# A hybrid decoder step: decay tiles by Abs and Exp on ScalarE, and the conv's leading tap there too

## The chip, the cores and the metric

The kernel runs on the 8 cores of one Trainium2 chip. A core has five engines that work side by side and meet through semaphores: TensorE (PE, matmul), VectorE (DVE), ScalarE (ACT), GpSimd (POOL) and SyncE (SP, here the issuer of most DMAs). The metric is the time on the device, in microseconds, of the slowest core. All cores run the same program on their own data.

## The reference, cut to what matters

One decoder layer is applied to a prompt of 1024 tokens and to 8 samples of 4 new tokens. Its first branch is a gated delta net, and the change touches how its keys, values and decays are made:

```python
qkv_a = silu(causal_dwconv(h @ w_in[:, :QKV_A], history, conv_a))   # 4 taps along time
k_a = l2norm(k_a);  beta = sigmoid(b_a);  g = -exp(a_log) * softplus(a_a + dt_bias)
gc = cumsum(g)                                                     # in a chunk
decay = where(i >= j, exp(gc[i] - gc[j]), 0)                       # (chunk, chunk) per head
m = where(i > j, (k_a * beta) @ k_a.T * decay, 0)
t_mat = inverse(eye + m)                                           # triangular
u, w = t_mat @ (v_a * beta), t_mat @ (k_a * beta * exp(gc))
```

With all g negative, gc falls along time, so for i >= j the exponent is -|gc[i] - gc[j]|. A second branch (differential attention with keys kb and values vb), a gate, an output projection and a feed-forward block with its own conv follow.

## The kernel before

Core c takes 128 prompt tokens and one sample as its own. For the delta net and the attention it also needs the keys and values of every token ahead of them, so each core first makes these for the whole sequence. This is the **prefix stage** (`prefix_stage`, up to about 320 us). The mixer (the recurrence over 8 tiles of 128 rows and one of 4), the attention and the feed-forward block follow.

The prefix stage works channel block by channel block: `ba` (beta and g for all heads), four keys `ka0` to `ka3` of the first branch, `kb0`, four values `va0` to `va3`, `kb1` to `kb3`, and `vb0` to `vb3`. A block is 128 channels by 1032 tokens, made in three thirds of 344 tokens. A third is 8 chunks of the model dimension times three products (L274 to L276), since weights and input are split in a rounded part (`high`, ScalarE, L748) and a rest (`low`, GpSimd, L664). Weights come in by SyncE (L510), one block at a time, as `low` sets their buffers free.

A `ka` or `va` block is evacuated by ScalarE from PSUM into `raw` (L784 to L786). VectorE then copies the sample's history into it (L942), multiplies by the leading tap (L943), and adds three taps (L945). ScalarE applies silu (`ska`, `sva`). A key is squared (L719), summed over channels by TensorE (`nka`, L580), rooted by ScalarE (L825), inverted by VectorE (L951), and scaled by GpSimd (L684); kb is normed the same way (`nkb`). A value is transposed by TensorE (`tva`, L644) and evacuated by ScalarE with beta as the scale (L872).

The decays come in the loops of va0 to va3, two row tiles `t` in each. GpSimd makes `gp` (L698), a masked copy of g; TensorE multiplies it by ones, which leaves gc[j] in every row of a PSUM bank (`row`, L610). VectorE subtracts gc[i] and takes the smaller of the difference and its negative (`neg`, L1007 and L1008). ScalarE makes the exponential (`es`, L858; for the last tiles also the `er` rows, L855) and sets the bank free. GpSimd multiplies by beta and a mask (`esl`, L705; L704 for the last tiles). TensorE makes the key products `kk` (L618), VectorE multiplies them by `esl` (`m`, L1018), and ScalarE's queue issues the store of `m` to DRAM (`mo`, L863). `row`, `kk`, `tva` and others share two PSUM banks in turn (`tp`), so each waits until the one before has been emptied.

When all eight `m` are stored, SyncE loads their 32x32 diagonal blocks (`load_blocks`, L497); VectorE inverts them row by row (`inv`, L1029 and L1030), with the reciprocals of kb1 and kb2 between; SyncE stores the inverses (L534, L536) and loads them in another layout (L505); and ScalarE and VectorE copy them into the mixer's tiles (L1379, L1413).

The order on each engine is a list that `prefix_orders` makes from due times, one unit for each block: `on(step, engine=time)`. An engine works strictly in that order. In the list of before, ScalarE has `va0 mo0 mo1 high8 sva0 es2 es3 va1 mo2 mo3 tva0 high9 sva1 es4 es5 va2`; VectorE has `nka3 neg0 neg1 nkb0 m0 m1 va0 neg2 neg3 m2 m3 va1 neg4 neg5 m4 m5 va2`; GpSimd has `gp2 gp3 low8 nkb0 esl2 esl3 gp4 gp5 low9`; TensorE has `va0/2 va1/0 row2 row3 va1/1 kk2 kk3 va1/2 tva0 va2/0 row4 row5 va2/1 kk4 kk5`.

## Time and profile before

| | |
|---|---|
| median of 3 runs | 697.65 us (696.81 to 697.79) |
| profiled execution | 696.76 us; its slowest core, core 3, spans 695.2 us |
| spans of the 8 cores | 687.0 to 695.2 us, mean granted clock 0.946 to 0.953 |
| TensorE matmul busy | 613.1 us (88%) |
| VectorE busy | 388.1 us (56%) |
| ScalarE busy | 227.9 us (33%) |
| GpSimd busy | 119.7 us (17%) |

The rows below are from core 3. L12 is line 12 of the kernel before. Times are in microseconds from the start of the span, unless marked ns. A timeline row has the start, the length, the engine, the line, the operation, what it writes and reads with shapes, how often, and in brackets the time in which the engine was idle before and what ended it. SPq and ACTq are an engine's queue of DMA issues. Matmul rows overlap, as the array is pipelined, and products in full fp32 appear twice in the counts.

### The profile page before, as it was taken

Reading aid. Unit: us, or ns where it says so; the run is one execution under the profiler, and the core shown is the slowest. Engines: PE = TensorE matmul, PEld = TensorE weight load, DVE = VectorE, ACT = ScalarE, POOL = GpSimd, SP = SyncE. Lnnn points to the kernel's source line nnn. Section 1 sums busy time; section 2 is a strip of 40 time slices with the busy share of each in tenths; the row PEclk is TensorE's granted clock in tenths of the full one; section 3 lists DMA queues with packets and bytes.
Section 4 is the critical chain, followed back from the end, with each engine's and each line's share of the span. In section 5 each row is a group of like instructions: output and inputs, shape, how many; then the busy total and the mean of one; then the engine's idle time right before and its main releaser. Section 6 shows DMA issues by size and latency. Waiting matters only on the chain.

```text
span 695.2 us, 12312 instructions; the slowest of 8 cores (687.0 to 695.2 us)
## 1 busy us (share of the span) xinstructions
PE 613.1 (88%) x4249; PEld 561.8 (81%) x4249; DVE 388.1 (56%) x618; ACT 227.9 (33%) x499; POOL 119.7 (17%) x77
## 2 busy tenths in 40 slices
PE   1889897786889996996989899996898989999998
PEld 0589796685889995995979899973558989999998
DVE  0685599777554489973444443216654436666600
ACT  2634464533554522313344221110344013222200
POOL 0244132358454112412000001010000000000000
PEclk9979999797999998999999999976999999999999
DMA  7711021012110502388962233760000867888881
GB/s 181 188 61 32 30 91 47 0 37 91 61 61 32 153 31 64 99 240 170 318 243 70 85 92 92 235 254 33 1 1 1 271 219 265 278 292 286 266 293 53
DMA packets 49462, 92.39 MB, mean 133 GB/s; under 512 B 19773, under 2 KB 29549, under 8 KB 48890
## 3 DMA queue, kind: packets, MB, share of 16 engines
q1 hardware_dynamic: 43178, 86.09, 39.1%
q10 hardware_dynamic: 5904, 4.47, 2.0%
q0 software_dynamic: 320, 1.05, 0.4%
q8 instruction: 35, 0.57, 0.3%
q14 instruction: 25, 0.20, 0.1%
HBM read 81.71 MB, written 9.89 MB: 132 GB/s over the span
## 4 chain that ended last, share of the span: by engine, by line
PE 55%; DVE 22%; issue 8%; ACT 6%; DMA 5%; SPq 2%; POOL 1%; DVEq 0%; ACTq 0%; POOLq 0%
PE banks L268 28%; DVE px_acc L945 4%; DVE px_sq L951 3%; PE banks L274 2%; PE banks L275 2%; PE banks L276 2%; PE banks L1643 2%; DMA xT<-in_xT 2%; DVE px_term L1029 2%; PE banks L1314 1%; DVE hx L922 1%; DVE px_acc L943 1%; PE banks L1621 1%; DMA inverses<-px_mblk 1%; PE banks L1270 1%
## 5 line engine op out<-in xcount | busy, mean ns | idle before, releaser
L274 PE MATMUL banks<-k_hH,px_hi 128*128 128x344 f32 x384 | 131.6, 343 | 0.9 <-POOL px_lo L664 0.9
L275 PE MATMUL banks<-k_hL,px_hi 128*128 128x344 f32 x384 | 124.4, 324 | 0.0
L276 PE MATMUL banks<-k_hH,px_lo 128*128 128x344 f32 x384 | 123.9, 323 | 0.0
L268 PE MATMUL banks<-ff_hf,ring 128*128 128x134 f32 x704 | 82.8, 281 | 2.3 <-DVE ff_hf L2016 2.3
L268 PEld LDWEIGHTS banks<-ff_hf,ring 128*128 128x128 f32 x704 | 82.6, 192 | 2.4 <-issue 2.4
L274 PEld LDWEIGHTS banks<-k_hH,px_hi 128*128 128x128 f32 x384 | 74.3, 194 | 3.7 <-issue 3.0
L275 PEld LDWEIGHTS banks<-k_hL,px_hi 128*128 128x128 f32 x384 | 74.0, 193 | 2.6 <-issue 2.0
L276 PEld LDWEIGHTS banks<-k_hH,px_lo 128*128 128x128 f32 x384 | 73.8, 192 | 0.0
L268 PE MATMUL banks<-k_hw,ring 128*128 128x134 f32 (+1 forms) x448 | 57.1, 283 | 4.7 <-ACT mr_rawq L1333 4.7
L664 POOL TENSOR_TENSOR px_lo<-k_raw_w,px_hi 128x1024 fp32r<-128x1024 f32 x16 | 45.3, 2829 | 80.6 <-ACT px_hi L748 80.4
L268 PEld LDWEIGHTS banks<-k_hw,ring 128*128 128x128 f32 x448 | 54.6, 194 | 5.2 <-issue 5.2
L951 DVE RECIPROCAL px_sq<-px_sq 128x1032 f32<-128x1032 f32 x8 | 52.8, 6601 | 7.7 <-ACT px_sq L825 7.1
L945 DVE SCALAR_TENSOR_TENSOR px_acc<-px_raw,k_taps_a,px_acc 128x1031 f32<-128x1031 f32 x24 | 39.9, 1662 | 2.6
L268 PE MATMUL banks<-ff_u,ring 128*128 128x134 f32 x352 | 40.5, 277 | 0.0
L268 PEld LDWEIGHTS banks<-ff_u,ring 128*128 128x128 f32 x352 | 40.4, 189 | 0.0
L2030 DVE SCALAR_TENSOR_TENSOR ff_acc<-ff_raw,k_taps_f,ff_acc 128x134 f32<-128x134 f32 x88 | 31.5, 358 | 9.2
L1029 DVE TENSOR_TENSOR px_term<-px_inv,px_mblk 128x1 f32<-128x1 f32 (+30 forms) x31 | 31.9, 1029 | 7.9 <-DMA px_mblk<-m_rows 5.0
L580 PE MATMUL banks<-px_sq,k_const 128*128 128x344 f32 x48 | 18.9, 539 | 15.3 <-ACT px_sq L719 8.8
L595 PE MATMUL banks<-x_sq,k_const 128*128 128x344 f32 x48 | 16.7, 516 | 15.6 <-ACT x_sq L726 15.6
L595 PEld LDWEIGHTS banks<-x_sq,k_const 128*128 128x128 f32 x48 | 10.4, 220 | 21.4 <-issue 17.7
L580 PEld LDWEIGHTS banks<-px_sq,k_const 128*128 128x128 f32 x48 | 10.3, 224 | 20.1 <-issue 17.7
L1991 ACT ACTIVATE ff_acc<-ff_acc 128x134 f32<-128x134 f32 x22 | 6.9, 315 | 46.5 <-DVEq L2031 46.5
(328 smaller groups left out, 1010.7 us busy)
## 6 DMA issues: line engine op xcount, KB each, us to landing
ring<-in_w_win SPq DMA_DIRECT2D x88, 512.0 KB, 5.0
k_raw_w<-in_w_pre SPq DMA_DIRECT2D x17, 512.0 KB, 3.6
ring<-in_w_down SPq DMA_DIRECT2D x16, 512.0 KB, 4.8
xT<-in_xT SPq DMA_DIRECT2D x3, 1376.0 KB, 14.4
ring<-in_w_down SPq DMA_DIRECT2D x8, 384.0 KB, 4.2
keys<-px_kst SPq DMA_DIRECT2D x4, 516.0 KB, 2.7
at_kT<-keys SPq DMA_DIRECT2D x1, 2064.0 KB, 9.8
m_rows<-px_m ACTq DMA_DIRECT2D x8, 256.0 KB, 2.3
```

The source lines that it names most:

```text
L268: ins = pe.matmul(out, k.ring[r][:, c * P:c * P + P], act(a), start=first and n == 0, stop=last and n == len(chunks) - 1)
L274: pe.matmul(out, w[0], a[0], start=start, stop=False)
L275: pe.matmul(out, w[0], a[1], start=False, stop=False)
L276: return pe.matmul(out, w[1], a[0], start=False, stop=stop)
L580: ins = pe.matmul(pj[u][:, b, 0:BW], k.c("ones" if q[:2] == "ka" else "ones64"), sq[sqs[q] % 2][:, b * BW:(b + 1) * BW], start=True, stop= ...
L595: ins = pe.matmul(pj[1][:, b, 0:BW], k.c("ones"), x_sq[:, c, thirds(b)], start=(c == 0), stop=(c == KC - 1))
L664: pool.tensor_tensor(lo[i % 2][:, :], k.raw_w[i % 2][:, :], hi[i % 2][:, :].bitcast(F32), ALU.subtract).then_inc(lo_ready, 1)
L945: ins = dve.scalar_tensor_tensor(A[:, 0:OUT], R[:, t:t + OUT], tap(t), A[:, 0:OUT], ALU.mult, ALU.add)
L951: dve.reciprocal(sq[q % 2][:, :], sq[q % 2][:, :]).then_inc(inverted, 1)
L1029: link(dve.tensor_tensor(term[:, 0:i, 0:i], above, repeat(mblk[:, i, 0:i], i), ALU.mult))
L1643: pe.matmul(out, qz[m][:, h * OWN:h * OWN + OWN], kT[:, h, c0:c0 + 512], start=True, stop=False)
L2030: link(dve.scalar_tensor_tensor(A, R[:, part, t:t + WN], tap(t), A, ALU.mult, ALU.add))
```

## The change

ScalarE makes the distance tile itself: four activations Abs with bias -gc[i], one for each head, read the bank that `row` left and write `es`; the bank is then free, and one Exp with scale -1 works in place. `neg` and its tiles go (their room stays reserved), a small tile `minus` of -gc is made once in `gc`, and `esl` waits for `es` by a semaphore of its own. The due time of `es` is 0.45 instead of 0.5, so ScalarE's list now has `va0 mo0 mo1 high8 es2 es3 sva0 va1`: each pair ahead of the `sva` of its loop. In the conv, ScalarE copies the history and multiplies by the leading tap right after the evacuation, with the waits for `acc` that VectorE had; VectorE begins at the second tap. The other engines' lists stay the same but for `neg`.

```diff
@@ -324,8 +324,7 @@
         n = first + t // 2
         on(f"gp{t}", pool=n + 0.0)
         on(f"row{t}", pe=n + third)
-        on(f"neg{t}", dve=n + 0.42)
-        on(f"es{t}", act=n + 0.5)
+        on(f"es{t}", act=n + 0.45)
         on(f"esl{t}", pool=n + 0.6)
         on(f"kk{t}", pe=n + 2 * third)
         on(f"m{t}", dve=n + 0.8)
@@ -386,9 +385,9 @@
      rows_sb) = (sem(n) for n in (
          "eps_set", "ones_in", "const_in", "wmix_in", "table_in", "bias_rows_out", "x_squared", "x_summed", "x_rooted", "x_scaled", "x_high", "win", "small_done", "lam_e", "rows_sb"))
     (hi_ready, lo_ready, zeroed, ba_ready, chain, gate_act, g_ready, exps_done, conv_in, conv_done, silu_done, squared, inverted, normed,
-     gp_ready, negd_ready, esl_ready, m_done, vs_ready, m_in, blk_ready, blk_out, pchain) = (sem(n) for n in (
+     gp_ready, es_ready, esl_ready, m_done, vs_ready, m_in, blk_ready, blk_out, pchain) = (sem(n) for n in (
          "hi", "lo", "zeroed", "ba", "chain", "gate_act", "g", "exps", "conv_in", "conv", "silu", "squared", "inverted", "normed",
-         "gp", "negd", "esl", "m", "vs", "m_in", "blk", "blk_out", "pchain"))
+         "gp", "es", "esl", "m", "vs", "m_in", "blk", "blk_out", "pchain"))
     sb = k.area("px", k.m_conv, M_END)
     raw = [sb(f"raw{u}", [P, RAW]) for u in range(2)]
     acc = [sb(f"acc{u}", [P, RAW]) for u in range(2)]
@@ -400,10 +399,11 @@
     m_term = sb.at[0]
 
     early = k.area("pxe", k.m_results, k.m_sig)
-    gp, negd, es, esl = ([sb(n + "0", [P, W]), early(n + "1", [P, W])] for n in ("gp", "negd", "es", "esl"))
+    gp, _, es, esl = ([sb(n + "0", [P, W]), early(n + "1", [P, W])] for n in ("gp", "room", "es", "esl"))
     ba = sb("ba", [P, NT, 2 * H])
     vs = [sb(f"vs{u}", [P, H, QN]) for u in range(2)]
     th, aa, mod = (sb(n, [P, NT, H]) for n in ("th", "aa", "mod"))
+    minus = sb("minus", [P, NT * H])
     hi, lo = ([k.put(f"px_{s}{u}", [P, KC * P], k.m_wsplit + (2 * i + u) * KC * P * 4, F32R) for u in range(2)] for i, s in enumerate(("hi", "lo")))
 
     k.packed = [k.put(f"packed{n}", [P, BLK, BLK], k.m_results + n * 4 * BLK * BLK) for n in range(2)]
@@ -698,8 +698,7 @@
                     pool.tensor_tensor(v(gp[u]), repeat(k.c("triu", n)[:, 0:n], H), over(gamma(k.g, t), n), ALU.mult).then_inc(gp_ready, 1)
                     link(pool.tensor_tensor(v(esl[u]), repeat(k.c("neglow", n)[:, 0:n], H), over(gamma(k.beta, t), n), ALU.mult))
                 else:
-                    b, q = tp_use[f"row{t}"][0]
-                    pool.wait_ge(tp_free[b], q + 1)
+                    pool.wait_ge(es_ready, t + 1)
                     if t >= PT - 2:
                         link(pool.tensor_tensor(hd(k.esq[0:n, t - PT + 2, 0:H * n]), v(es[u]), repeat(k.c("triu", n)[:, 0:n], H), ALU.mult))
                     pool.tensor_tensor(v(esl[u]), v(esl[u]), v(es[u]), ALU.mult).then_inc(esl_ready, 1)
@@ -783,9 +782,16 @@
                     grp = pj[u][:, 2, T - 2 * BW - 8:T - 2 * BW].rearrange("p (g c) -> p g c", g=2)[:, :, 1:TA]
                     act.activation(k.last_a[:, ch, :].rearrange("p (g c) -> p g c", g=2), grp, ACT.Copy)
                     evacuate(raw[a % 2][:, TA - 1:TA - 1 + SEQ], pj[u])
+                    act.activation(raw[a % 2][:, S0:S0 + TA - 1], k.hist_a[:, ch, :], ACT.Copy)
                     act.activation(raw[a % 2][:, S0 + TA - 1:RAW], tail, ACT.Copy).then_inc(slot_free[u], 1)
+                    if a >= 2 and convs[a - 2][:2] == "ka":
+                        act.wait_ge(silu_done, a - 1)
+                    elif a >= 2:
+                        b0, q0 = tp_use["t" + convs[a - 2]][-1]
+                        act.wait_ge(tp_done[b0], q0 + 1)
+                        act.wait_ge(vs_ready, a - 2 - H + 1)
                     act.wait_ge(slot_free[u], n + 1)
-                    act.sem_inc(conv_in, 1)
+                    act.activation(acc[a % 2][:, 0:OUT], raw[a % 2][:, 0:OUT], ACT.Copy, scale=k.taps_a[:, ch, 0:1]).then_inc(conv_in, 1)
                 elif s[:2] == "kb":
                     h = idx(s)
                     if h >= 2:
@@ -849,13 +855,18 @@
                 t = idx(s)
                 n = n_of(t)
                 b, q = tp_use[f"row{t}"][0]
-                act.wait_ge(negd_ready, t + 1)
+                act.wait_ge(tp_done[b], q + 1)
                 if t >= PT - 2:
                     w0, c0 = {PT - 2: (0, n - HALO), PT - 1: (HALO, 0), PT: (HALO + OWN, 0)}[t]
                     act.activation(k.er[:, :, w0:w0 + n - c0], hd(tp[b][:, 0:H * n])[:, :, c0:n], ACT.Exp)
                 if t >= 2:
                     act.wait_ge(esl_ready, t - 1)
-                act.activation(es[t % 2][0:n, 0:H * n], negd[t % 2][0:n, 0:H * n], ACT.Exp).then_inc(tp_free[b], 1)
+                E = es[t % 2][0:n, 0:H * n]
+                for h in range(H):
+                    ins = act.activation(E[:, h * n:h * n + n], tp[b][0:n, h * n:h * n + n], ACT.Abs, bias=minus[0:n, t * H + h:t * H + h + 1])
+                ins.then_inc(tp_free[b], 1)
+                act.wait_ge(tp_free[b], q + 1)
+                act.activation(E, E, ACT.Exp, scale=-1.0).then_inc(es_ready, 1)
             elif kind(s) == "mo":
 
                 t = idx(s)
@@ -929,18 +940,6 @@
                 R, A = raw[a % 2], acc[a % 2]
                 tap = lambda t: k.taps_a[:, ch, t:t + 1]
                 dve.wait_ge(conv_in, a + 1)
-                if a == 0:
-                    dve.wait_ge(zeroed, 3)
-                if a >= 2:
-
-                    if convs[a - 2][:2] == "ka":
-                        dve.wait_ge(silu_done, a - 1)
-                    else:
-                        b, q = tp_use["t" + convs[a - 2]][-1]
-                        dve.wait_ge(tp_done[b], q + 1)
-                        dve.wait_ge(vs_ready, a - 2 - H + 1)
-                link(dve.tensor_copy(R[:, S0:S0 + TA - 1], k.hist_a[:, ch, :]))
-                link(dve.tensor_scalar(A[:, 0:OUT], R[:, 0:OUT], tap(0), None, ALU.mult))
                 for t in range(1, TA):
                     ins = dve.scalar_tensor_tensor(A[:, 0:OUT], R[:, t:t + OUT], tap(t), A[:, 0:OUT], ALU.mult, ALU.add)
                     link(ins) if t < TA - 1 else ins.then_inc(conv_done, 1)
@@ -991,21 +990,10 @@
                 dve.wait_ge(tp_done[b], q + 1)
                 dve.tensor_copy(k.gcs[:, :, :], hd(tp[b][:, 0:128], 2)[:, :, 0:NT * H]).then_inc(tp_free[b], 1)
                 dve.wait_ge(tp_free[b], q + 1)
+                dve.tensor_scalar(minus[:, :], k.gcs[:, 0, :], -1.0, None, ALU.mult)
                 dve.tensor_tensor(k.kdx[:, :], k.gcs[:, 1, :], k.gcs[:, 0, :], ALU.subtract).then_inc(gate_act, 1)
                 dve.wait_ge(exps_done, 1)
                 link(dve.scalar_tensor_tensor(k.nbe[:, :], k.beta[:, :], -1.0, k.eg[:, :], ALU.mult, ALU.mult))
-            elif kind(s) == "neg":
-                t = idx(s)
-                n = n_of(t)
-                v = negd[t % 2][0:n, 0:H * n]
-                b, q = tp_use[f"row{t}"][0]
-                dve.wait_ge(tp_done[b], q + 1)
-                if t >= 2:
-
-                    b0, q0 = tp_use[f"row{t - 2}"][0]
-                    dve.wait_ge(tp_free[b0], q0 + 1)
-                link(dve.tensor_tensor(hd(v), hd(tp[b][0:n, 0:H * n]), over(gamma(k.gcs[:, 0, :], t), n), ALU.subtract))
-                dve.scalar_tensor_tensor(v, v, -1.0, v, ALU.mult, ALU.min).then_inc(negd_ready, 1)
             elif kind(s) == "m":
                 t = idx(s)
                 n = n_of(t)
```

## Rows read from the trace of the kernel before

**Rows 1.** Waits of TensorE from 30 to 300 us: who for whom; total, times, longest.
```profile
PE banks L580 <- ACT px_sq L719: 8.8, 1, 8.8
PE banks L618 <- ACT px_es L858: 7.7, 3, 4.1
PE banks L580 <- ACT px_kst L797: 6.5, 1, 6.5
```
**Rows 2.** Timeline of VectorE, keys and va1: start us, us, engine, line, operation, count.
```profile
112.70 0.10 DVE L942 COPY px_raw<-k_hist_a 128x3 f32<-128x3 f32 x1
112.91 2.96 DVE L943 TENSOR_SCALAR px_acc<-px_raw,k_taps_a 128x1031 f32<-128x1031 f32 x1
115.98 6.02 DVE L945 SCALAR_TENSOR_TENSOR px_acc<-px_raw,k_taps_a,px_acc 128x1031 f32<-128x1031 f32 x3
...
179.94 0.76 DVE L943 TENSOR_SCALAR px_acc<-px_raw,k_taps_a 128x1031 f32<-128x1031 f32 x1
180.81 4.10 DVE L945 SCALAR_TENSOR_TENSOR px_acc<-px_raw,k_taps_a,px_acc 128x1031 f32<-128x1031 f32 x3
```
**Rows 3.** Timeline of GpSimd beside the first three of those; in brackets idle before.
```profile
112.93 2.40 POOL L684 TENSOR_TENSOR k_kTa<-k_kTa,px_sq 128x1032 f32<-128x1032 f32 x1 [10.54 <-DVE px_sq L951]
115.28 2.83 POOL L664 TENSOR_TENSOR px_lo<-k_raw_w,px_hi 128x1024 fp32r<-128x1024 f32 x1
```
**Rows 4.** Timeline of TensorE at the key products; in brackets the idle time before.
```profile
170.63 3.35 PE L618 MATMUL banks<-k_kTa 128*128 128x128 f32 x16 [4.11 <-ACT px_es L858]
189.92 2.02 PE L618 MATMUL banks<-k_kTa 128*128 128x128 f32 x16 [1.74 <-ACT px_es L858]
207.70 3.05 PE L618 MATMUL banks<-k_kTa 128*128 128x128 f32 x16 [1.85 <-ACT px_es L858]
```
**Rows 5.** TensorE by stretch: length, busy us (instructions), granted clock, DMA share, GB/s.
```profile
170.60:174.00 3.40, 3.37 (x17) 0.57 0.00 0
210.40:215.20 4.80, 4.80 (x28) 0.83 0.00 0
```
**Rows 6.** Timeline of VectorE, the second instruction of `neg2`.
```profile
166.34 2.08 DVE L1008 SCALAR_TENSOR_TENSOR px_negd<-px_negd 128x512 f32<-128x512 f32 x1
```
**Rows 7.** Timelines of four engines where the inverse chain begins and ends.
```profile
220.93 3.44 POOL L664 TENSOR_TENSOR px_lo<-k_raw_w,px_hi 128x1024 fp32r<-128x1024 f32 x1 [7.55 <-ACT px_hi L748]
224.97 4.46 SPq L497 DMA_DIRECT2D px_mblk<-m_rows  x4
...
233.80 2.36 DVE L1029 TENSOR_TENSOR px_term<-px_inv,px_mblk 128x1 f32<-128x1 f32 x1 [4.99 <-DMA px_mblk<-m_rows]
...
326.65 1.05 ACT L1379 ACTIVATE mx_U<-packed 32x1024 f32<-32x1024 f32 x1 [5.96 <-DMA packed<-inverses]
...
328.23 11.02 PE L268 MATMUL banks<-k_hw,ring 128*128 128x137 f32 x80 [4.66 <-ACT mr_rawq L1333]
```
**Rows 8.** Groups of ScalarE from 60 to 320 us, by shape: busy us, mean ns, idle before.
```profile
L748 ACT ACTIVATE px_hi<-k_raw_w 128x1024 fp32r<-128x1024 f32 x14 | 15.0, 1073 | 6.2 <-DVE px_m L1018 4.8 <-ACT px_raw L786 0.8 <-ACT px_acc L805 0.5
```
**Rows 9.** Timelines of ScalarE and TensorE in the loops of va0 and va1.
```profile
168.56 1.28 ACT L858 ACT_TABLE_LOAD   x1 [0.40 <-DVE px_negd L1008]
169.85 0.63 ACT L858 ACTIVATE px_es<-px_negd 128x512 f32<-128x512 f32 x1
...
180.52 2.18 ACT L872 ACTIVATE k_vb<-banks,k_beta 128x128 f32<-128x128 f32 x8 [1.11 <-issue]
182.52 1.02 PE L610 MATMUL banks<-px_gp,k_const 128*128 128x512 f32 x2
```
**Rows 10.** Timelines of TensorE, ScalarE and VectorE at the norm of kb0.
```profile
142.87 1.90 PE L580 MATMUL banks<-px_sq,k_const 128*128 128x344 f32 x6
145.60 1.28 ACT L825 ACT_TABLE_LOAD   x1
148.12 6.60 DVE L951 RECIPROCAL px_sq<-px_sq 128x1032 f32<-128x1032 f32 x1 [3.26 <-ACT px_sq L825]
```
**Rows 11.** One loop by engine: length, busy PE, PEld, DVE, ACT, POOL (instructions), clock, DMA, GB/s.
```profile
178.00:196.00 18.00, 16.26 (x106) 15.02 (x104) 10.18 (x11) 9.34 (x21) 9.21 (x7) 1.00 0.17 58
```

## The prediction

> **What bounds the kernel now.** The change lies wholly in the prefix stage, which ends near 320 us, so I read that stage and then what hands over to the next. First the waits of TensorE. From 30 to 300 us its projections run nearly back to back, and three kinds of wait carry most of the rest: 8.8 us once, for the square of the last key ka3 (L719); 7.7 us in three pieces, for the decay exponentials (L858), because a key product `kk` needs the PSUM bank that `es` sets free; and 6.5 us once, for the evacuation of kb3 (L797) [rows 1]. The reader is to see that the engine named is seldom the one that causes the wait.
>
> The cause of the first is VectorE together with GpSimd. A key's round on VectorE is the history copy, the leading tap, three taps and a reciprocal. The leading tap took 2.96 us and the taps 6.02, against 0.76 and 4.10 in a round with GpSimd idle [rows 2]. What holds them is GpSimd: its `nka` (112.93 to 115.33) covers the leading tap, its `low` (115.28 to 118.11) the taps [rows 3]. So 2.96 - 0.76 = 2.2 us and 6.02 - 4.10 = 1.9 us of a round are GpSimd's passes, and those the change leaves.
>
> The cause of the second is order. `kk2`, `kk4` and `kk6` began 4.11, 1.74 and 1.85 us late, and the first and third batch then took 3.35 and 3.05 us where the second took 2.02 [rows 4]. The granted clock tells why: 0.57 in the first, a mix of the levels 1.2 and 2.4 GHz, and still 0.83 in the stretch behind the third [rows 5]. VectorE makes `neg` only behind a whole conv, and its second instruction is held by GpSimd too: 2.08 us, from 166.34 [rows 6].
>
> The stage's end has two chains. When the last conv, the stores of the products and GpSimd's eleventh `low` are through, SyncE fetches the blocks (224.97), and VectorE works on the inverses from 233.80 with hardly a break; they go to DRAM and back, ScalarE had waited 5.96 us for them at 326.65, and TensorE 4.66 us for ScalarE at 328.23 [rows 7]. The other chain is the projections. A gain has to reach both, and it does, as both follow the pace of the va loop; the 6.5 us wait hangs on a reciprocal in the middle of the inverse and moves with it.
>
> **The change part by part.** First ScalarE's prices. The leading tap, an activation on 1031 columns: 1.07 us, by the 1024-column copy; a wait for ScalarE's own result: some 0.25 us, by the 0.8 us idle in three cases before that copy [rows 8]. Four Abs on 128 columns of PSUM: nearest in form are eight activations of that size, from PSUM and with a pointer operand, in 2.18 us [rows 9], so 4 x 0.27 = 1.1 us. Bounds: 0.63, one 512-column Exp [rows 9], to 4 x 1.07 = 4.3. I take 1.1. The three-column copy: 0.1, as an estimate by VectorE's [rows 2].
>
> (a) Key rounds. VectorE loses the copy and the leading tap, but GpSimd's two passes must now fall between the three taps. A round was 0.10 + 2.96 + 6.02 + 6.60 (the reciprocal, [rows 10]) = 15.7 us; it becomes 4.10 + 2 x 2.2 + 6.60 = 15.1. With the link saved, 0.7 us; three rounds (ka1 to ka3) lie before the 8.8 us wait: 2.1 us. Bounds: nothing, if the passes take the room, to 3 x 3.1 = 9.3, if both hide beside the reciprocal. ScalarE's extra 1.4 us per key is done as the reciprocal before it ends, and so hidden; without that cover a round gives back up to 1.4.
>
> The Trainium skill (ScalarE: Activation LUTs, Rules for kernel authors) advises VectorE, not ScalarE, for multiplications. The trace bears that out where the port is free, 0.76 us against 1.07, not where GpSimd holds it, 2.96. By that rule each round would lose 0.3 us, and the sum below would be 8.3 instead of 11.3.
>
> (b) `neg` gone ahead of kb0's norm. TensorE's sums ended at 144.77, ScalarE's table load came at 145.60, right behind `es1`, and the reciprocal sat idle 3.26 us until 148.12 [rows 10]. With Abs straight from PSUM, ScalarE is through with `es1` before the sums end: 0.8 us. Bounds: 0 to 3.3.
>
> (c) `es` of the va loop waits for the row product, no longer for VectorE, and the due times put each pair ahead of `sva`. Behind it on ScalarE are queued `sva`, the next evacuation, two issues of stores, the transposes' evacuation and `high`. A bank is free after Abs, before the Exp. The first bank is freed some 1.1 us after its row product, the second after Abs, 0.25, load 1.28, Exp 0.63 [rows 9] and Abs: 4.4 us. Between rows and `kk` TensorE has a third of a projection, 24 products and some 3.7 us (of 106 instructions in 16.26, [rows 11]), and the second `kk` comes about 1 us after the first, so the waits go. kk2: 4.11 and the slow clock, 3.35 - 2.02 = 1.3, together 5.4. kk4: 1.7. kk6: 1.85, 1.0 for its slow batch, and 4.80 x 0.17 = 0.8 behind it [rows 4, 5]: 3.7. In all 10.8. Bounds: 0 (Abs as late as `neg`) to 10.8.
>
> (d) What ScalarE gets. Before the transposes' evacuation now stand copy, wait and leading tap, 0.1 + 0.25 + 1.07 = 1.4 us. It began at 180.52 and has freed its first bank after half, at 181.6; the row product that takes that bank began at 182.52 [rows 9], 0.9 us later. It now waits about 0.4. Three loops and row8: 1.6 us; `kk7` waits another 0.5, since `es6` has its `er` part too. Together -2.1. ScalarE's loop: busy 9.34 of 18 us, TensorE busy 16.26 [rows 11]; add 1.4, 8 x 0.27 + 2 x 0.25 = 2.7, and some 0.9 for issuing the stores, which is not counted as busy: 14.3. A cover of about 2 us stays.
>
> (e) Before the block fetch: 1.4 us more on ScalarE ahead of `high11`, less the 1.05 by which `low11` (3.44 us, [rows 7], against 2.40 of a free pass, [rows 3]) is held by the last conv's taps, which now end earlier. -0.3. Behind it the inverse, the DRAM trip and the mixer keep their lengths. The new `minus` instruction (36 columns) follows the bank's release, and no engine waits there.
>
> Sum: 2.1 + 0.8 + 10.8 - 2.1 - 0.3 = 11.3 us. The profiled execution took 696.76 (span 695.2), 0.9 under the median of 697.65. So 685.5 against its own time, 686.4 at the level of the median.
>
> The Trainium skill (ScalarE: Activation LUTs, What ACT_TABLE_LOAD costs) counts some 2.66 us for a switch of tables, 1.28 of load and 1.38 of drain. The trace has the load, and the Exp begins 0.01 us behind it, 169.85 after 168.56 + 1.28 [rows 9], so no drain shows. By the page, as an estimate, a pair's second Abs would come 1.4 later, each of three loops would lose about 1.2, and the sum would be 7.7.
>
> **The rivals.**
> 1. Part of the gain. GpSimd takes (a)'s room, the clock stays mixed behind the waits that remain (2.1 us of (c)), and (d) costs double: 11.3 - 2.1 - 2.1 - 2.1 = 5.0, so 692.6; gains from 4 to 9 belong here. For it: waits for `gp` stay, and the clock fell behind a wait as short as 1.85. Against: `es` needs nothing of VectorE.
> 2. Abs has a table of its own. A pair has three more loads, 3.8 us, over a cover of 2: three times 1.8, and 3 before kb0's norm: 8.4 back, 694.8. Against: Square and Copy between other functions show no load. The Trainium skill (ScalarE: Activation LUTs, Table sets) lists abs in every set; no row here has an Abs.
> 3. The tap is dearer where it goes: the round becomes bound by ScalarE's tap instead of VectorE's, (a) is -0.9, sum 8.3: 689.4. For it: 1.07 against 0.76. Against: 2.96.
> 4. A table load holds ScalarE longer in front of an Exp that follows Abs: 7.7, 690. Against: the 0.01 us.
> 5. The gain meets another end: the block fetch or the DRAM trip stays put. 0 to 1, so 697.2. Against: the fetch waits for ScalarE and GpSimd alone.
> 6. Slower: ScalarE bounds the loop. Place: the eight Abs of a pair, with all of ScalarE's loop behind them. It decides from 0.27 + 2/8 = 0.52 us each; the time is worse than before from about 0.27 + (2 + 11.3/4)/8 = 0.9. At the bound, 1.07: 8 x 0.8 - 2 = 4.4 in each of four pairs, 17.6 back: 704. Against: eight in 2.18.
>
> **How the numbers follow.** Forecast (gain 9 to 14.5) 0.57; rivals 1: 0.20; 2: 0.03; 3: 0.04; 4: 0.02; 5: 0.06; 6: 0.08. A measurement of this kernel can't tell less than 0.2% (1.4 us) from no change. Faster: 0.57 + 0.20 + 0.03 + 0.04 + 0.02 = 0.86; same 0.06; slower 0.08. The range leaves out rivals 5 and 6 above and gains over 14 below: 683 to 694.8. Time 686.4.
>
> **What would show it.** Right: no wait of `kk` (L618) for `px_es`; its three batches near 2.0 us; the taps of a key still held by GpSimd, to about 8 us; the wait for ka3's square still near 8 us, but some 2 us earlier; short waits of rows for transposes; the block fetch near 213.5, the inverse from 222.5. Wrong: two loads in an `es`, Abs over 0.4 us each, TensorE waiting microseconds for the transposes' evacuation, or the block fetch moved less than the products.

## The result, and the profile after

The changed kernel takes 0.9795 of the time before, 95% interval 0.9762 to 0.9827: some 14.3 us less (12.1 to 16.6). Its median of ten runs is 685.95 us (680.39 to 692.89), beside 697.6 for ten of the kernel before. In some runs one die (cores 0 to 3 or 4 to 7) shows a lower granted clock and takes longer, so ratios, and the medians over cores below, use undisturbed runs and dies alone, while the median of all ten holds some of the others and lies nearer to before.

That the forecast of 686.4 meets the median of all runs is thus chance in part: the ledger behind it, 11.3 us, was some 3 us short, and 14.3 lies just inside the gains of 9 to 14.5 that it allowed for. The profiled execution took 679.12 us, its span is 677.6, on core 7, and the rows here are from that core unless another is named. The end of `ba` lies 0.27 us later in it (its transposes begin at 61.22, at 60.95 in the trace of before), so 0.27 is added to shifts between the two.

The page of the changed kernel, busy time and then the chain that ended last by engine:

```profile
PE 605.7 (89%) x4249; PEld 555.2 (82%) x4249; DVE 362.6 (54%) x585; ACT 246.6 (36%) x551; POOL 119.2 (18%) x77
...
PE 60%; DVE 17%; issue 7%; ACT 7%; DMA 5%; SPq 2%; POOL 1%; DVEq 0%; ACTq 0%; POOLq 0%
```

VectorE lost 25.5 us of work and ScalarE gained 18.7, against 14.3 us of time; neither sum is the gain. The waits of TensorE from 30 to 300 us (who for whom; total, times, longest), as in [rows 1]:

```profile
PE banks L580 <- ACT px_sq L718: 7.4, 1, 7.4
...
PE banks L580 <- ACT px_kst L803: 5.7, 1, 5.7
PE banks L610 <- POOL pxe_gp L698: 1.9, 1, 1.9
PE banks L610 <- POOL px_gp L698: 1.7, 1, 1.7
```

The wait for `px_es`, 7.7 us before, is gone whole. The two for `gp` were there before too, and stay. The key products, in the timeline of TensorE, answer [rows 4]:

```profile
162.15 1.95 PE L618 MATMUL banks<-k_kTa 128*128 128x128 f32 x16
...
177.86 1.95 PE L618 MATMUL banks<-k_kTa 128*128 128x128 f32 x16
...
193.55 1.95 PE L618 MATMUL banks<-k_kTa 128*128 128x128 f32 x16
```

No idle time stands before any, and each batch takes 1.95 us, where the first had 3.35 and the third 3.05. Three stretches (length, busy us and instructions of PE, PEld, DVE, ACT and POOL, granted clock, DMA share, GB/s), for [rows 5] and [rows 11]:

```profile
150.00:160.00 10.00, 6.39 (x24) 4.30 (x23) 8.12 (x6) 5.98 (x13) 7.70 (x5) 0.83 0.14 53
162.20:164.20 2.00, 2.00 (x19) 2.00 (x18) 0.00 (x0) 0.33 (x2) 2.00 (x2) 1.00 0.67 244
178.00:196.00 18.00, 18.00 (x122) 17.02 (x121) 7.68 (x6) 14.81 (x33) 11.17 (x10) 1.00 0.28 89
```

At `kk2` the granted clock is now 1.00, the level of 2.4 GHz, against 0.57. In the loop TensorE is busy all of 18 us, against 16.26, and ScalarE 14.81, where the forecast had 14.3 with the issue of the stores. A mixed clock, 0.83, is left at the two `gp` waits; the experiment `m_first` comes back to it. ScalarE in one loop, by its timeline (in brackets idle before; ACTq is its queue of DMA issues):

```profile
168.03 0.18 ACT L783 ACTIVATE k_last_a<-banks 128x6 f32<-128x6 f32 x1 [5.50 <-PE banks L276]
...
169.43 1.16 ACT L794 ACTIVATE px_acc<-px_raw,k_taps_a 128x1031 f32<-128x1031 f32 x1
169.50 0.81 ACTq L874 DMA_DIRECT2D m_rows<-px_m  x2
170.49 2.16 ACT L883 ACTIVATE k_vb<-banks,k_beta 128x128 f32<-128x128 f32 x8
...
173.54 1.14 ACT L866 ACTIVATE px_es<-banks,px_minus 128x128 f32<-128x128 f32 x4
174.76 1.28 ACT L869 ACT_TABLE_LOAD   x1
176.05 0.63 ACT L869 ACTIVATE px_es<-px_es 128x512 f32<-128x512 f32 x1
176.59 1.12 ACT L866 ACTIVATE pxe_es<-banks,px_minus 128x128 f32<-128x128 f32 x4
177.81 0.63 ACT L869 ACTIVATE pxe_es<-pxe_es 128x512 f32<-128x512 f32 x1
```

Four Abs take 1.14 us, a pair has one table load, and Exp begins 0.01 us behind it. The tap (1.16 us from 169.43) runs while ScalarE's queue already issues the stores (0.81 us from 169.50). VectorE's last two key rounds and kb0's reciprocal, for [rows 2] and [rows 10]:

```profile
96.18 7.88 DVE L944 SCALAR_TENSOR_TENSOR px_acc<-px_raw,k_taps_a,px_acc 128x1031 f32<-128x1031 f32 x3
103.97 6.59 DVE L950 RECIPROCAL px_sq<-px_sq 128x1032 f32<-128x1032 f32 x1
110.49 7.84 DVE L944 SCALAR_TENSOR_TENSOR px_acc<-px_raw,k_taps_a,px_acc 128x1031 f32<-128x1031 f32 x3
...
144.53 6.60 DVE L950 RECIPROCAL px_sq<-px_sq 128x1032 f32<-128x1032 f32 x1 [9.23 <-ACT px_sq L831]
```

GpSimd beside the first taps, and its eleventh `low`, for [rows 3] and [rows 7]:

```profile
96.40 3.22 POOL L684 TENSOR_TENSOR k_kTa<-k_kTa,px_sq 128x1032 f32<-128x1032 f32 x1 [9.14 <-DVE px_sq L950]
99.58 3.37 POOL L664 TENSOR_TENSOR px_lo<-k_raw_w,px_hi 128x1024 fp32r<-128x1024 f32 x1
...
205.15 3.29 POOL L664 TENSOR_TENSOR px_lo<-k_raw_w,px_hi 128x1024 fp32r<-128x1024 f32 x1 [6.64 <-ACT px_hi L747]
```

The stage's end, from the timelines of four engines, for [rows 7]:

```profile
209.04 4.17 SPq L497 DMA_DIRECT2D px_mblk<-m_rows  x4
...
217.14 0.16 DVE L1017 TENSOR_TENSOR px_term<-px_inv,px_mblk 128x1 f32<-128x1 f32 x1 [6.31 <-DMA px_mblk<-m_rows]
...
310.34 1.06 ACT L1367 ACTIVATE mx_U<-packed 32x1024 f32<-32x1024 f32 x1 [5.65 <-DMA packed<-inverses]
...
311.92 11.09 PE L268 MATMUL banks<-k_hw,ring 128*128 128x137 f32 x80 [4.35 <-ACT mr_rawq L1321]
```

Block fetch (224.97 to 209.04), start of the inverse (233.80 to 217.14) and the copy into the mixer (326.65 to 310.34) all come some 16 us earlier on these two cores, and the waits that end the stage keep their lengths (5.65 against 5.96, 4.35 against 4.66). So the gain is made before the fetch and carried through.

### The profile page after: what moved, and what is told of

Its sections match the earlier page's. It is cut to its first block, busy times and chain, and to the rows that moved or that the text cites. A ratio compares the mean times of both kernels' runs of the same rounds, so it can differ in the third digit from the quotient of the medians.

```text
span 677.6 us, 12290 instructions; the slowest of 8 cores (669.6 to 677.6 us)
## 1 busy us (share of the span) xinstructions
PE 605.7 (89%) x4249; PEld 555.2 (82%) x4249; DVE 362.6 (54%) x585; ACT 246.6 (36%) x551; POOL 119.2 (18%) x77
## 3 DMA queue, kind: packets, MB, share of 16 engines
q0 software_dynamic: 320, 1.05, 0.5%
## 4 chain that ended last, share of the span: by engine, by line
PE 60%; DVE 17%; issue 7%; ACT 7%; DMA 5%; SPq 2%; POOL 1%; DVEq 0%; ACTq 0%; POOLq 0%
PE banks L268 28%; PE banks L274 3%; PE banks L275 3%; PE banks L276 3%; DVE px_acc L944 3%; DVE px_sq L950 3%; PE banks L1631 2%; DVE px_term L1017 2%; DMA xT<-in_xT 2%; PE banks L1302 2%; DVE hx L933 1%; DMA inverses<-px_mblk 1%; PE banks L580 1%; PE banks L1258 1%; PE banks L1609 1%
## 5 line engine op out<-in xcount | busy, mean ns | idle before, releaser
L274 PE MATMUL banks<-k_hH,px_hi 128*128 128x344 f32 x384 | 130.2, 339 | 0.9 <-POOL px_lo L664 0.9
L268 PE MATMUL banks<-ff_hf,ring 128*128 128x134 f32 x704 | 81.2, 277 | 2.3 <-DVE ff_hf L2004 2.3
L268 PEld LDWEIGHTS banks<-ff_hf,ring 128*128 128x128 f32 x704 | 81.0, 189 | 2.4 <-issue 2.4
L268 PEld LDWEIGHTS banks<-k_hw,ring 128*128 128x128 f32 x448 | 56.1, 198 | 4.9 <-issue 4.7
L944 DVE SCALAR_TENSOR_TENSOR px_acc<-px_raw,k_taps_a,px_acc 128x1031 f32<-128x1031 f32 x24 | 46.6, 1943 | 18.3 <-ACT px_acc L794 16.0
L595 PE MATMUL banks<-x_sq,k_const 128*128 128x344 f32 x48 | 16.2, 499 | 15.7 <-ACT x_sq L725 15.7
L595 PEld LDWEIGHTS banks<-x_sq,k_const 128*128 128x128 f32 x48 | 9.9, 211 | 21.4 <-issue 17.6
L580 PEld LDWEIGHTS banks<-px_sq,k_const 128*128 128x128 f32 x48 | 10.2, 224 | 18.1 <-issue 15.7
## 6 DMA issues: line engine op xcount, KB each, us to landing
xT<-in_xT SPq DMA_DIRECT2D x3, 1376.0 KB, 14.5
```

Of the source, the lines that this page charges most:

```text
L268: ins = pe.matmul(out, k.ring[r][:, c * P:c * P + P], act(a), start=first and n == 0, stop=last and n == len(chunks) - 1)
L274: pe.matmul(out, w[0], a[0], start=start, stop=False)
L580: ins = pe.matmul(pj[u][:, b, 0:BW], k.c("ones" if q[:2] == "ka" else "ones64"), sq[sqs[q] % 2][:, b * BW:(b + 1) * BW], start=True, stop= ...
L595: ins = pe.matmul(pj[1][:, b, 0:BW], k.c("ones"), x_sq[:, c, thirds(b)], start=(c == 0), stop=(c == KC - 1))
L944: ins = dve.scalar_tensor_tensor(A[:, 0:OUT], R[:, t:t + OUT], tap(t), A[:, 0:OUT], ALU.mult, ALU.add)
```

## The experiments

Single cores of one kernel differ by some us, so kernels are compared by two marks: from the start of the last product of `ba` to the first transpose of va0, and to the first instruction of the inverse, each the median over the cores. They are worked out from the timelines of the cores. The eight cores of the changed kernel reach the inverse between 156.5 and 162.2 us, so a difference of 1 us between two medians decides nothing.

| kernel | ratio to before (95%) | to tva0, us | to the inverse, us |
|---|---|---|---|
| before | 1 | 121.0 | 175.4 |
| the change | 0.9795 (0.9762 to 0.9827) | 110.8 | 160.5 |
| es_only | 0.9864 (0.9817 to 0.9912) | 114.5 | 163.1 |
| conv_only | 0.9920 (0.9885 to 0.9955) | 113.0 | 167.0 |
| order_back | 0.9937 (0.9906 to 0.9969) | 112.6 | 174.1 |
| m_first | 0.9696 (0.9647 to 0.9744) | 104.9 | 153.4 |
| nka_late | 0.9720 (0.9682 to 0.9758) | 107.9 | 156.9 |
| both | 0.9629 (0.9596 to 0.9663) | 101.2 | 149.9 |
| abs_twice | 0.9803 (0.9773 to 0.9833) | 111.3 | 162.9 |
| tap_twice | 0.9782 (0.9756 to 0.9807) | 109.7 | 161.1 |

The first four experiments ran on one chip, the next four on another, where the kernel before took 719.0 us against 698.8; the change itself was not among the latter, so these are set beside it by the marks. In the diffs `...` stands for lines left out.

**es_only: the conv's part undone.** VectorE has the history copy and the leading tap again.

```diff
-  act.activation(raw[a % 2][:, S0:S0 + TA - 1], k.hist_a[:, ch, :], ACT.Copy)
...
-  act.activation(acc[a % 2][:, 0:OUT], raw[a % 2][:, 0:OUT], ACT.Copy, scale=k.taps_a[:, ch, 0:1]).then_inc(conv_in, 1)
+  act.sem_inc(conv_in, 1)
...
+  link(dve.tensor_copy(R[:, S0:S0 + TA - 1], k.hist_a[:, ch, :]))
+  link(dve.tensor_scalar(A[:, 0:OUT], R[:, 0:OUT], tap(0), None, ALU.mult))
```

> The decay part of the change alone: Abs and Exp on ScalarE, with its order, and the conv's history copy and leading tap back on VectorE. Theory (the change is two separate gains, and the order of the decays is the larger): the key rounds stay as before, so the square of ka3 is waited for at about 126 us (122.3 with the whole change), but the three waits of the key products for px_es are gone; of the gain some three quarters stay, about 11 us: 687. Rival (VectorE's load is what counts, and moving the conv's tap carries the gain): under 4 us, so above 693.

Measured: 9.5 us less than before (6.1 to 12.8); waits of TensorE on core 6:

```profile
PE banks L580 <- ACT px_sq L718: 9.0, 1, 9.0
...
PE banks L580 <- ACT px_kst L796: 5.8, 1, 5.8
```

The wait for ka3's square is back to 9.0, none for `px_es` is there, and the inverse comes 12.3 us earlier than before. The decays alone carry most of the gain.

**conv_only: the decays' part undone.** `neg` and the one Exp are back, with their due times.

```diff
-  on(f"es{t}", act=n + 0.45)
+  on(f"neg{t}", dve=n + 0.42)
+  on(f"es{t}", act=n + 0.5)
...
-  ins = act.activation(E[:, h * n:h * n + n], tp[b][0:n, h * n:h * n + n], ACT.Abs, bias=minus[0:n, t * H + h:t * H + h + 1])
+  act.activation(es[t % 2][0:n, 0:H * n], negd[t % 2][0:n, 0:H * n], ACT.Exp).then_inc(tp_free[b], 1)
```

> The conv part of the change alone: history copy and leading tap on ScalarE, the distance tiles still made by VectorE behind the conv. Theory: the key rounds shorten as with the whole change, 3.7 us at ka3's square; the first key product of the va loops still waits, some 1.5 us instead of 4.1 since va0's conv ends earlier, the other two about 1.7 as before; gain 6 to 8 us: 690. Rival (VectorE's load carries the gain): the waits for px_es go too, about 14 us: 684.

Measured: 5.6 us less (3.1 to 8.0), and 8.4 at the inverse. Waits of TensorE on core 3:

```profile
PE banks L580 <- ACT px_sq L719: 7.4, 1, 7.4
...
PE banks L618 <- ACT px_es L865: 4.6, 3, 1.8
```

The wait for `px_es` fell from 7.7 to 4.6 with VectorE still making `neg`: a conv without its leading tap lets the first `neg` of va0 come sooner (0.94 us of wait instead of 4.11), while the other two stay near 1.8, as the theory had it. So the two parts overlap. At the inverse they gain 12.3 and 8.4 alone and 14.9 together; the ledger, which gave the conv 2.1 and the decays the rest, is one way to divide it.

**order_back: the due time alone.** Abs and Exp on ScalarE, but each pair behind the silu of its loop, as before.

```diff
-  on(f"es{t}", act=n + 0.45)
+  on(f"es{t}", act=n + 0.5)
```

> The changed kernel with one due time set back (es at 0.5 instead of 0.45), so that each pair of decay steps stands behind sva in ScalarE's list. Theory (the order counts as much as the engine): the pair waits for the conv through sva; the first key product of a loop waits about 0.5 us, the second 2.5, in three loops some 8 us of the gain: 693. Rival (Abs straight from PSUM frees the bank soon enough in any order): within 1.5 us of the changed kernel: 686 to 687.

Measured: 4.4 us less than before (2.2 to 6.6), so some 10 of the 14.3 are lost, where the theory had 8; the inverse comes 1.3 earlier instead of 14.9. Waits of TensorE on core 6:

```profile
PE banks L618 <- ACT px_es L866: 4.8, 2, 4.4
PE banks L618 <- ACT pxe_es L866: 4.1, 3, 1.9
```

8.9 us of waits for `es` are back, with nothing on VectorE between row and exponential. ScalarE's timeline on that core shows what holds it:

```profile
157.36 1.28 ACT L825 ACT_TABLE_LOAD   x1 [4.68 <-DVE px_acc L944]
...
159.72 1.13 ACT L866 ACTIVATE px_es<-banks,px_minus 128x128 f32<-128x128 f32 x4
```

The silu ahead of it waits 4.68 us for VectorE's taps, and Abs stands behind the silu. The place in ScalarE's list counts for more than the engine: `conv_only`, with the same conv, the old order and VectorE's `neg`, reaches the inverse 7.1 us sooner than Abs and Exp on ScalarE in that order (167.0 against 174.1), though their ratios, 0.9920 and 0.9937, do not tell them apart. The new order with `neg` on VectorE was not run. Why 4.4 us of time are left where the inverse gains 1.3 was not settled.

**m_first: the wait that the ledger left standing.** GpSimd's `gp2` waits until `m0` has used the `esl` tile that the step fills anew, and `m0` stands behind kb0's reciprocal (6.60 us) on VectorE. One due time puts `m0` and `m1` ahead of it.

```diff
-  on(f"m{t}", dve=n + 0.8)
+  on(f"m{t}", dve=n + 0.79)
```

> The changed kernel with one due time earlier (m at 0.79 instead of 0.8), so that VectorE makes m0 and m1 ahead of kb0's reciprocal, in a stretch in which it sat idle 9.2 us. Theory: row2 and row3 no longer wait for gp2 and gp3 (1.73 and 1.88 us), and the clock doesn't fall behind them (about 1 us): 4 to 4.6 us less than the changed kernel, about 681.5. Rival (the reciprocal, now 0.8 us later, is what the next steps wait for): no gain, or up to 1 us slower.

Measured: the inverse 7.1 us earlier than with the change. On core 1, `row2` in the timeline of TensorE has no wait before it:

```profile
151.23 1.02 PE L610 MATMUL banks<-px_gp,k_const 128*128 128x512 f32 x2
```

and the stretch that had 0.83 of the clock and 6.39 us of TensorE's work with the change, on core 7, has 1.00 and 10.00:

```profile
150.00:160.00 10.00, 10.00 (x63) 9.04 (x63) 9.79 (x4) 6.01 (x13) 8.57 (x4) 1.00 0.47 164
```

The waits are 3.6 us and 4 to 4.6 were expected; the gain is 7.1, of which 5.9 lie ahead of the first transpose. The changed kernel's own cores show what the clock has in that: on core 1 the same two waits, 1.73 and 1.89 us, left it at 1.00.

```profile
150.00:160.00 10.00, 6.62 (x36) 5.38 (x37) 6.60 (x5) 8.05 (x15) 9.23 (x6) 1.00 0.14 53
```

From `row2` to the first transpose, cores 1 and 2 of the changed kernel take 13.3 us at a granted clock of 1.00, core 7 takes 14.7 at 0.88, and the other five 15.7 to 16.1 at 0.78 or 0.79; with `m_first` it is 11.9. So the clock falls behind the two waits on six cores of eight, and costs 1.4 us more on one and some 2.5 on the others. What makes the 1.2 us behind the first transpose these rows do not show.

**nka_late: GpSimd's passes spread.** `nka0` and `nka1` come after the next conv, so that one pass, not two, lies between three taps.

```diff
-  on("n" + s, pe=n, act=n + 0.07, dve=n + 0.12, pool=n + 0.57)
+  on("n" + s, pe=n, act=n + 0.07, dve=n + 0.12, pool=n + (0.97 if h in "01" else 0.57))
...
+  if s in ("nka0", "nka1"):
+      pool.wait_ge(conv_done, 3 + q)
```

> The changed kernel with GpSimd's scaling of ka0 and ka1 moved behind the taps of ka2 and ka3 (behind low5 and low6 in its list, with a wait for the conv), so that it runs beside a reciprocal. Theory (after the change GpSimd's two passes between the taps are what a key round loses): each of two rounds loses one pass, 1.9 us; the taps of ka2 and ka3 take about 6.0 us instead of 7.9 and the wait for ka3's square falls from 7.4 to about 3.7 us: 3.7 us less than the changed kernel. Rival (ScalarE's evacuation and leading tap bound the round): under 1.5 us.

Measured on core 4, VectorE's timeline:

```profile
96.17 5.93 DVE L946 SCALAR_TENSOR_TENSOR px_acc<-px_raw,k_taps_a,px_acc 128x1031 f32<-128x1031 f32 x3
102.02 6.60 DVE L952 RECIPROCAL px_sq<-px_sq 128x1032 f32<-128x1032 f32 x1
108.53 5.91 DVE L946 SCALAR_TENSOR_TENSOR px_acc<-px_raw,k_taps_a,px_acc 128x1031 f32<-128x1031 f32 x3
```

Three taps took 4.10 us with GpSimd idle [rows 2], 5.93 with one pass, 7.88 with two: 1.83 for the first and 1.95 for the second. The waits of TensorE on the same core:

```profile
PE banks L580 <- ACT px_sq L720: 3.8, 1, 3.8
PE banks L610 <- POOL pxe_gp L700: 2.9, 1, 2.9
PE banks L610 <- POOL px_gp L700: 2.1, 1, 2.1
```

The square's wait fell by 3.6, from 7.4 to 3.8, those for `gp` rose by 1.4 to 5.0, and the inverse comes 3.6 earlier than with the change.

**both: the last two edits together.**

> m_first and nka_late together. Theory (they shorten waits that follow one another): the gains add, 6.9 measured for m_first and 3.7 expected for nka_late, 10.6 us under the changed kernel, about 673. Rival (the second begins to wait for TensorE's own work): 8 us or less.

Measured: 0.9629 of before, the fastest version, and the inverse 10.6 us earlier than with the change: 7.1 and 3.6 add up. Waits of TensorE on core 2:

```profile
PE banks L580 <- ACT px_sq L720: 3.8, 1, 3.8
PE banks L580 <- ACT px_kst L805: 3.0, 1, 3.0
```

**abs_twice: how much room ScalarE has.** Four more Abs into the reserved tiles ahead of each four, 1.0 us per `es`.

```diff
+  for h in range(H):
+      act.activation(room[t % 2][0:n, h * n:h * n + n], tp[b][0:n, h * n:h * n + n], ACT.Abs, bias=minus[0:n, t * H + h:t * H + h + 1])
```

> The changed kernel with each set of four Abs made twice (the first into spare tiles, output unused): 1.1 us more for each row tile, 2.2 a pair, on ScalarE. By the recorded ledger (a loop of ScalarE has a cover of 2 us): 0.2 us a loop and 0.7 ahead of kb0's norm, some 1.3 us slower than the changed kernel. By the changed kernel's trace (the cover is that of each bank: kk5 and kk7 need the second Abs, which ended 1.2 and 0.4 us ahead of need): kk5 waits 1.1 us, kk7 1.9, kb0's norm 0.8, together 3.8 us slower.

Measured: the inverse 2.4 us later than with the change. Waits of TensorE on core 5:

```profile
PE banks L618 <- ACT pxe_es L868: 2.7, 2, 1.7
PE banks L610 <- POOL px_gp L698: 2.4, 1, 2.4
```

The waits stand where the room is least: the second `kk` of a pair (1.0 and 1.7 us), and `row2`, 0.7 longer. Over all cores the stretch between the first transposes of va0 and va1 grows from 15.7 to 17.0 us, the next from 15.7 to 17.6, and kb0's reciprocal starts 0.6 later behind TensorE's sums: 3.8 us together, what the trace's theory had. That the inverse is only 2.4 later is within what its median can tell. Twice the Abs is 0.56 us for each head, and rival 6 decides from 0.52: its price, 8 x 0.56 - 8 x 0.27 - 2 = 0.3 in each of four pairs, is 1.3. That is too little, since what counts is not the cover of a loop but that of each bank: the pairs of va1 and va2 pay 1.3 and 1.9 us, that of va0 nothing.

**tap_twice: step (d) by itself.** A second leading tap, into a tile not in use, in each va block, ahead of the real one.

```diff
+  if s[:2] == "va":
+      act.activation(flat(vst[:, :, :]), raw[a % 2][:, 0:SEQ], ACT.Copy, scale=k.taps_a[:, ch, 0:1])
```

> The changed kernel with the leading tap of the four value blocks made twice (the first into an idle tile, unused): 1.06 us more on ScalarE ahead of the transposes' evacuation. By the recorded step (d) (the tap's whole time stands ahead of it and the rows are already 0.4 late): rows wait 1 us more in each of four loops, 4.3 us slower than the changed kernel. By the changed kernel's trace (the tap runs while ScalarE's queue issues the two stores, so it cost 0.1 us and 0.8 of slack is left): rows wait about 0.4 in each, the block fetch moves 1, 2 to 2.5 us slower.

Measured: the inverse 0.6 us later than with the change. A wait of TensorE on core 1, and ScalarE's timeline there:

```profile
PE banks L610 <- ACT k_vb L885: 1.2, 3, 0.4
```

```profile
166.23 1.16 ACT L795 ACTIVATE px_vst<-px_raw,k_taps_a 128x1024 f32<-128x1024 f32 x1
166.33 0.81 ACTq L876 DMA_DIRECT2D m_rows<-px_m  x2
167.29 1.14 ACT L796 ACTIVATE px_acc<-px_raw,k_taps_a 128x1031 f32<-128x1031 f32 x1
168.33 2.15 ACT L885 ACTIVATE k_vb<-banks,k_beta 128x128 f32<-128x128 f32 x8
```

Another 1.06 us ahead of the transposes' evacuation makes three rows wait some 0.4 us each, and six of the eight cores show such waits; the trace of the change has none. Over all cores the stretches between the first transposes of va0, va1, va2 and va3 grow from 15.7, 15.7 and 13.2 us to 16.5, 16.6 and 13.6: 2.1 in all, as the trace's theory had it, and half of what step (d) would give. Where the part beyond the waits arises was not followed. The inverse shows only 0.6 of it, because the median reaches the first transpose 1.1 us sooner, with three cores, not two, at the full clock behind the `gp` waits.

**Repeats on a third chip.** The change, `m_first`, `both` and `abs_twice` again.

> The changed kernel itself once more, as the measure for the three beside it on the same chip. Both theories: 0.9795 of the time of before, within the interval 0.976 to 0.983.

> m_first once more beside the changed kernel. Theory: 0.010 of the time of before below the changed kernel (6.9 us, of which 3.6 are the two waits for gp and the rest the clock that no longer falls behind them and GpSimd's passes that no longer meet va0's taps). Rival (what m_first showed over the two waits was the other chip): 4 us, 0.006.

> m_first and nka_late together once more beside the changed kernel. In nka_late's trace the wait for ka3's square fell by 3.7 us but the wait for gp3 rose by 1.0 and the clock stayed low longer, so that at kk2 only 1.7 was left. Theory (m_first takes away the waits that swallowed it): the full 3.7 us on top of m_first, 0.015 of before below the changed kernel. Rival (it is swallowed elsewhere): 1.7 us or less on top of m_first, 0.012.

> abs_twice once more beside the changed kernel. Its trace has kk5 waiting 1.0 us and kk7 1.7 for the second Abs. By the trace's theory 3 to 4 us over the changed kernel, 0.005 of before; by the recorded ledger's cover of 2 us a loop 1.3 us, 0.002.

Measured, to the inverse: 159.8 (four cores), 155.1 (two cores), 150.6 (all cores) and 163.1 (two cores), so the order comes again, and the distances roughly: 4.7 and 9.2 under the change, 3.3 above it, against 7.1, 10.6 and 2.4. For `m_first` 4.7 lies nearer to its rival's 4 than to its theory's 6.9, so its gain is some 5 to 7 us. Only `both` has a ratio there, 0.959 (0.951 to 0.967); whether the totals of the other three repeat stays open.

## Why the prediction was right, and where it was not

The mechanism and its place held: the products no longer wait for `es`, their batches take 1.95 us, the block fetch moves with them, and the end of the stage follows. The sizes did not all hold. On the two cores compared, and by the medians of the same steps over all eight cores of both kernels:

| step | forecast, us | two cores, us | all cores, us |
|---|---|---|---|
| (a) end of the wait for ka3's square | 2.1 | 3.9 (125.99 to 122.32) | 3.9 |
| (b) kb0's norm, at `row2` | 0.8 | 0.0 (156.60 to 153.01: 3.9 in all) | 0.4 |
| (c) `kk2`, at the first transpose | 5.4 | 6.5 (177.87 to 167.72: 10.4 in all) | 5.5 |
| (c) `kk4`, (c) `kk6` | 1.7 and 3.7 | 2.0 and 3.8 | 2.0 and 3.7 |
| (d) more work on ScalarE | -2.1 | 0 | 0 |
| (e) before the block fetch | -0.3 | +0.7 | -0.4 |
| sum, at the inverse | 11.3 | 16.9 | 14.9 |

The two cores flatter the change, and the last column, whose medians add up to the sum only roughly, says where the ledger fell short: 1.8 us in (a) and 2.1 in (d).

**(a) was mis-sized: 3.9 us, not 2.1.** It took a GpSimd pass between taps at 2.2 us, by the leading tap that one had held; it costs 1.9. And it gave all three rounds two passes, while the taps of ka1 have one before and after. A round with two fell from 15.7 to 14.3 us, not 15.1, two such rounds are 2.8, and ka1's round gave 1.05, its copy and leading tap. That the passes move into the taps' room, and that the wait stays, was right: 7.4 us were left, as forecast near 8, and `nka_late` shows them to be the cause of half of it.

**(b) came, and was lost beside it on these cores.** The reciprocal's idle time behind ScalarE's root went as forecast: it starts 3.9 us earlier, and TensorE's sums 3.1 (142.87 to 140.04). What missed is that these 0.8 us were not gained ahead of the next wait: TensorE's products between the square's wait and the sums took 0.8 longer than in the trace of before, as the granted clock behind that wait was 0.76 instead of 0.82; `row2`, 8.48 us behind the reciprocal's start in both traces, is as early as the square was.

**(c) held.** Of the 6.5 us at `kk2`, 4.11 are the wait and 1.40 the batch; the other 1.0 lies in the products before and behind it, and it is core 7's, whose clock fell less: over all cores the term gave 5.5. The place of `es` ahead of `sva`, which the prediction named beside the engine, is what carries it, by `order_back`.

**(d) failed: 0, not -2.1.** The step put 1.4 us ahead of the transposes' evacuation. From the start of the block's evacuation to that of the transposes' there were 2.33 us before (178.19 to 180.52), and 2.46 now (168.03 to 170.49). The step added in line what runs side by side. History copy and wait are nearly free, as the tap begins 0.09 us after the last copy ends (169.15 + 0.19), and the tap runs beside the issue of two stores, for which ScalarE had idled 1.11 us before [rows 9]. No row waits for transposes and `kk7` waits for nothing. `tap_twice` bears out that there was room: only a second tap uses it up, and then the rows wait 0.4 us, not 1.

**(e) is too small to judge:** +0.7 on the two cores and -0.4 by the medians, where single cores of one kernel take 3.4 to 7.4 us from the first transpose of va3 to the inverse; `low11` is still held, 3.29 us.

The Trainium skill (ScalarE: Activation LUTs, Rules for kernel authors) would leave the leading tap on VectorE. The tap costs 1.16 us on ScalarE, and 0.76 on a VectorE that is alone [rows 2]; yet `es_only`, which leaves it there, is 2.6 us behind the change at the inverse and 3.7 at the first transpose. So rival 3 is out, by the 2.96 us of a held VectorE.

**The other rivals.** 1, part of the gain, is out: 14.9 us at the inverse against 4 to 9. 2 and 4 are out by the rows of ScalarE: one load in a pair, Exp 0.01 us behind it, and four Abs of 1.14. 5 is out, since the fetch moved as much as the products. 6 did not come in, at 0.28 us per Abs; `abs_twice` shows that at 0.56 the loss is above what rival 6 reckoned, 3.8 us instead of 1.3.

What the ledger had no step for is the pair of `gp` waits. They stood beside the rows it read, 2.2 and 1.5 us in the trace of before, and with the clock behind them are worth 5 to 7 us, more than any step but (c).

## What to carry to other kernels

When work moves to an engine with an in-order list, read what stands ahead of the waiting instruction there: the same instructions behind one more wait lost some 10 of 14 us. Price a wait of TensorE with the granted clock of the products behind it, which here added some 2.5 us to 3.6 us of waits on most cores. Before charging an engine for an added instruction, look for work of its own queue that runs beside it, and test the charge by doubling the instruction. Read such a test on several cores and in the stretch where it acts: the slowest core of `tap_twice` shows no wait where six others do.

## What the runs showed of the hardware

VectorE and GpSimd held each other where a tap and a pass met. Each GpSimd pass adds 1.8 to 1.95 us to three taps, though it lasts about 2.4 itself [rows 3]; with two beside the taps each takes 3.22 to 3.37. The reciprocal, with one input, took 6.6 us wherever it ran. The Trainium skill (SBUF — State Buffer, Who interferes with whom) says that a VectorE instruction with two SBUF inputs and a GpSimd instruction that reads SBUF exclude each other, and that one with at most one SBUF input, outside the modes that use two ports, does not contend. The trace agrees for the taps (4.10, 5.93 and 7.88 us), and for the reciprocal; the leading tap, with one input, was held too, 2.96 against 0.76, and the Trainium skill counts that kind of operation among those that can take the shared ports.

The issue of two DMAs by ScalarE's queue overlapped a running activation: 0.81 us of issue, from 169.50, beside a tap from 169.43 to 170.59.

The granted clock did not follow the length of a wait alone: before, the batch behind 1.74 us ran at its full pace, 2.02 us, and the one behind 1.85 us took 3.05 [rows 4]. In the changed kernel the same two waits, 1.73 and 1.89 us, left the clock at 1.00 on two cores and at 0.78 to 0.88 on six. What decides between them these runs do not show.
